# Queries of the expert router computed for two heads at a time in blocks 1, 2 and 3

## The edit

For blocks 1, 2 and 3 the queries of two heads are computed at once. A piece is now four of the eight row groups by 512 columns (still 1 MB), so a pair of heads takes two pieces, one tick apart, every 16 ticks; the second continues the sum in the same bank. Block 0 stays at one head and 256 columns. Blocks 2 and 3 no longer share a bank: block 3 uses bank 5. Queries, transposed queries and scores of a pair are copied 512 columns at a time. In the scratch tile `rt` the scores now lie where the queries lay, so the copy of a query waits until the heads before have been routed. Candidates and one-hot tiles move within `rt`.

```diff
--- before.py
+++ after.py
@@ -101,15 +101,31 @@
 AV_BANK = 6
 SU_BANK = 7
 
-ROUTE = ["query", "copy_q", "query_T", "copy_qT", "scores", "copy_scores", "top_1", "top_2", "best", "gate_exp",
-         "pick", "routed"]
+BOTH_BANK = 5
+ASK_AT = {"query": 0, "copy_q": 2, "query_T": 2, "copy_qT": 3, "scores": 3, "copy_scores": 4}
+CHOOSE_AT = {"top_1": 5, "top_2": 6, "best": 7, "gate_exp": 8, "pick": 8, "routed": 9}
 QUERY_LEAD = 16
 X_BUF, X_USE = (0, 1, 0, 2), (1, 1, 2, 1)
 MADE_WITH = {0: (0,), 1: (1,), 2: (2, 3)}
-STEP_AT = {"query": 0, "copy_q": 2, "query_T": 2, "copy_qT": 3, "scores": 3, "copy_scores": 4, "top_1": 5, "top_2": 6,
-           "best": 7, "gate_exp": 8, "pick": 8, "routed": 9}
 GRID = (2, 4)
 PASS_2_AT, LINEAR_AT, TURN_AT, STICK_1_AT = 1, 1, 26, 26
+
+
+def together(b):
+
+    return 2 if b else 1
+
+
+def ask(b, h, t):
+
+    late = together(b) - 1
+    out = [(t + half, ("query", (b, h, half))) for half in range(together(b))]
+    return out + [(t + at + late, (step, (b, h))) for step, at in ASK_AT.items() if step != "query"]
+
+
+def choose(b, h, t):
+
+    return [(t + at, (step, (b, h))) for step, at in CHOOSE_AT.items()]
 
 
 def tile_steps(i):
@@ -158,8 +174,7 @@
     take(4)
     plan += [("turn_x1", 0), ("copy_x1T", 0)]
     take(1)
-    for step in ROUTE:
-        plan.append((step, (0, 0)))
+    plan += [step for _, step in ask(0, 0, 0) + choose(0, 0, 0)]
     take(6)
     return plan, fill
 
@@ -263,10 +278,11 @@
         pairs += more + last
         pairs += stick((2,), t2, GRID[b])[0] if b == 0 else turned_rows(2, 1, GRID[b])
     heads = [(b, h) for h in range(1, PH)] + [(b + 1, 0)] * (b < NB - 1)
-    for r, head in enumerate(heads):
-        for step in ROUTE:
-            if head[0] in MADE_WITH or STEP_AT[step] > STEP_AT["copy_scores"]:
-                pairs.append((8 * (r + 1) - QUERY_LEAD + STEP_AT[step], (step, head)))
+    for r, (m, h) in enumerate(heads):
+        t = 8 * (r + 1) - QUERY_LEAD
+        if m in MADE_WITH and h % together(m) == 0:
+            pairs += ask(m, h, t)
+        pairs += choose(m, h, t)
     for at, step in sorted(pairs, key=lambda pair: pair[0]):
         if at >= 0:
             assert at < TICKS
@@ -288,7 +304,7 @@
     states = [(step, c) for c in range(2, 7) for step in ("su", "state")]
     for _, step in wins[0][1]:
         plan.append(step)
-        if step[0] in ("copy_q", "copy_qT"):
+        if step[0] in ("copy_q", "copy_qT") and step[1][0] == 0:
             left_over(plan, 2)
             plan += states[:2]
             states = states[2:]
@@ -416,13 +432,13 @@
 
         x1T_of = [x1T[:], x1T[:], x1T[:], stick_sb[:, 0:1024].rearrange("p (k t) -> p k t", k=KC)]
         held = stick_sb[:, 1024:3072].rearrange("p (h s n) -> p h s n", h=PH, s=2)
-        q_both = [rt[:, 0:256], rt[:, 0:256], stick_sb[:, 3072:3584]]
-        qT_both = [rt[:, 256:512], rt[:, 256:512], stick_sb[:, 3584:4096]]
-        sc = rt[:, 512:768].rearrange("p (s n) -> p s n", s=2)
-        sc2 = rt[:, 768:1024].rearrange("p (s n) -> p s n", s=2)
-        cand = rt[:, 1024:1280]
-        cand2 = rt[:, 512:768]
-        onehot = rt[:, 768:1280].rearrange("p (s k a) -> p s k a", s=2, k=TOPK)
+        q_both = [rt[:, 0:256], rt[:, 0:512], rt[:, 0:512], stick_sb[:, 3072:3584]]
+        qT_both = [rt[:, 512:768], rt[:, 512:1024], rt[:, 512:1024], stick_sb[:, 3584:4096]]
+        sc = rt[:, 0:512].rearrange("p (h s n) -> p h s n", h=2, s=2)
+        sc2 = rt[:, 512:768].rearrange("p (s n) -> p s n", s=2)
+        cand = rt[:, 768:1024]
+        cand2 = rt[:, 1024:1280]
+        onehot = rt[:, 512:1024].rearrange("p (s k a) -> p s k a", s=2, k=TOPK)
         gates = small[:, 0:256]
         top = small[:, 256:288].rearrange("p (s k) -> p s k", s=2)
         topf = small[:, 288:320].rearrange("p (s k) -> p s k", s=2)
@@ -479,7 +495,7 @@
                 sp_eng.dma_start(w_buf[g], w_v[:, :, COLS[g]:COLS[g] + 512]).then_inc(w_in_sem[g], 16)
 
             def load_piece(i):
-                step, (b, j) = PIECES[i]
+                step, (b, j) = PIECES[i][0], PIECES[i][1][:2]
                 if step == "mix":
                     src = wo_v[:, 2 * j:2 * j + 2, :]
                     dst = piece[i % WST].rearrange("p (k n) -> p k n", k=2)
@@ -487,8 +503,10 @@
                     src = w_v[:, j:j + 4, COLS[b]:COLS[b] + 512]
                     dst = piece[i % WST].rearrange("p (k n) -> p k n", k=4)
                 else:
-                    src = wq_v[:, :, j * QW:(j + 1) * QW]
-                    dst = piece[i % WST].rearrange("p (k n) -> p k n", k=KC)
+                    n = together(b)
+                    ks = slice(PIECES[i][1][2] * KC // n, (PIECES[i][1][2] + 1) * KC // n)
+                    src = wq_v[:, ks, j * QW:(j + n) * QW]
+                    dst = piece[i % WST].rearrange("p (k n) -> p k n", k=KC // n)
                 sp_eng.dma_start(dst, src).then_inc(piece_in[i % WST], 16)
 
             def load_ln(dst, first, done):
@@ -799,36 +817,42 @@
                                      x_sb[b][:, k * P:(k + 1) * P], ident[:])
                 mm.then_inc(x1T_done, 1)
 
-            def query(b, h):
-                n = PIECE_AT["query", (b, h)]
-                blocks = MADE_WITH[b]
-                if h == 0:
-                    pe.wait_ge(x1T_copied, blocks[-1] + 1)
+            def score_banks(b):
+                return [(m, bank[ROUTE_BANK if m < 3 else BOTH_BANK]) for m in MADE_WITH[b]]
+
+            def query(b, h, half):
+                n = PIECE_AT["query", (b, h, half)]
+                parts = together(b)
+                if h == 0 and half == 0:
+                    pe.wait_ge(x1T_copied, MADE_WITH[b][-1] + 1)
                     if b == 0:
                         pe.wait_ge(mix_used, 1)
-                if b or h:
-                    pe.wait_ge(sc_copied, b * PH + h)
+                if half == 0 and (b or h):
+                    pe.wait_ge(sc_copied, ORD["copy_scores", (b, h)] - 1)
                 pe.wait_ge(piece_in[n % WST], 16 * (n // WST + 1))
-                wq = piece[n % WST].rearrange("p (k n) -> p k n", k=KC)
-                for i, m in enumerate(blocks):
-                    for k in range(KC):
-                        mm = t.matmul(bank[ROUTE_BANK][:, i * QW:(i + 1) * QW], x1T_of[m][:, k, :], wq[:, k, :],
-                                      start=k == 0, stop=k == KC - 1)
+                wq = piece[n % WST].rearrange("p (k n) -> p k n", k=KC // parts)
+                for m, bk in score_banks(b):
+                    for k in range(KC // parts):
+                        mm = t.matmul(bk[:, 0:parts * QW], x1T_of[m][:, half * (KC // 2) + k, :], wq[:, k, :],
+                                      start=half == 0 and k == 0, stop=half == parts - 1 and k == KC // parts - 1,
+                                      skip_group_check=True)
                 mm.then_inc(q_done, 1)
 
             def query_T(b, h):
-                pe.wait_ge(q_copied, b * PH + h + 1)
-                for s in range(2 * len(MADE_WITH[b])):
-                    mm = t.transpose(bank[ROUTE_BANK][:, s * P:(s + 1) * P], q_both[b][:, s * P:(s + 1) * P], ident[:])
+                pe.wait_ge(q_copied, ORD["copy_q", (b, h)])
+                for m, bk in score_banks(b):
+                    for s in range(2 * together(b)):
+                        mm = t.transpose(bk[:, s * P:(s + 1) * P], q_both[m][:, s * P:(s + 1) * P], ident[:])
                 mm.then_inc(qT_done, 1)
 
             def scores(b, h):
-                pe.wait_ge(qT_copied, b * PH + h + 1)
+                pe.wait_ge(qT_copied, ORD["copy_qT", (b, h)])
                 if (b, h) == (0, 0):
                     pe.wait_ge(keys_in, 16)
-                for s in range(2 * len(MADE_WITH[b])):
-                    mm = t.matmul(bank[ROUTE_BANK][:, s * P:(s + 1) * P], qT_both[b][:, s * P:(s + 1) * P],
-                                  keys[:, h * QW + s % 2 * P:h * QW + (s % 2 + 1) * P], start=True, stop=True)
+                for m, bk in score_banks(b):
+                    for s in range(2 * together(b)):
+                        mm = t.matmul(bk[:, s * P:(s + 1) * P], qT_both[m][:, s * P:(s + 1) * P],
+                                      keys[:, h * QW + s * P:h * QW + (s + 1) * P], start=True, stop=True)
                 mm.then_inc(sc_done, 1)
 
             def values(g):
@@ -1050,17 +1074,22 @@
                                        bank[X1T_BANKS[b][i]][:].rearrange("p (k n) -> p k n", k=4), ACT.Copy)
                 ins.then_inc(x1T_copied, 1)
 
+            def score_banks(b):
+                return [(m, bank[ROUTE_BANK if m < 3 else BOTH_BANK][:, 0:together(b) * QW]) for m in MADE_WITH[b]]
+
             def copy_q(b, h):
-                act.wait_ge(q_done, b * PH + h + 1)
+                act.wait_ge(q_done, ORD["query", (b, h, together(b) - 1)])
                 if b or h:
-                    act.wait_ge(qT_done, b * PH + h)
```

(30 more changed lines are left out.)

## What the kernel has to compute

```python
def peer_ffn(x, w_query, sub_keys, expert_u, expert_v):
    xt = x.reshape(T, D)
    qry = (xt @ w_query).reshape(T, PEER_HEADS, 2, PEER_HALF)          # 8 heads, 2 halves of 128
    scores = jnp.einsum('thpc,hpnc->thpn', qry, sub_keys)              # 128 keys a half
    s_top, i_top = lax.top_k(scores, PEER_TOPK)                        # 16 of each half
    cand = s_top[:, :, 0, :, None] + s_top[:, :, 1, None, :]           # 16 x 16 sums
    best, pos = lax.top_k(cand, PEER_TOPK)                             # 16 of 256
    idx = jnp.take_along_axis(cand_idx, pos, axis=-1)
    gate = jax.nn.softmax(best, axis=-1)
    # per token: 8 x 16 = 128 expert rows u and v are gathered
    h = gelu(einsum('tkd,td->tk', expert_u[idx], x))
    out = einsum('tk,tkd->td', gate * h, expert_v[idx])
```

## Where the time went without the edit

| | before |
|---|---|
| median of the timed runs | 1578.4 us |
| profiled execution, its own time | 1572.79 us |
| its span | 1570.8 us |
| busy share: TensorE / VectorE / ScalarE / GpSimd | 82% / 71% / 37% / 39% |
| TensorE's mean granted clock | 0.95 |
| bytes moved, mean rate | 607.50 MB, 387 GB/s |
| share of the chain that ended last: TensorE / DMA | 41% / 39% |
| pieces of `w_query` loaded | 24 of 1024 KB |

### Profiler output for the unedited kernel

One profiled execution on the slowest core, in us unless ns is written; L12 is line 12 of the kernel. 1 busy time (PEld: TensorE's weight loads), 2 busy tenths in 40 slices (PEclk: granted clock), 3 DMA queues, 4 the chain that ended last, 5 costly groups with the idle time before them and its releaser, 6 DMA issues.

```text
span 1570.8 us, 12378 instructions
## 1 busy us (share of the span) xinstructions
PE 1289.1 (82%) x3588; PEld 625.1 (40%) x3588; DVE 1112.8 (71%) x2460; ACT 587.1 (37%) x1604; POOL 610.9 (39%) x529
## 2 busy tenths in 40 slices
PE   8997999979789899789676888778876777777775
PEld 3454455444345444444343344444422332232222
DVE  0226778967788777887897776787888866767644
ACT  0322323464456355443243333333333433333322
POOL 0001333445344344443344443444455354444440
PEclk9998999999899999999889999999989899999998
DMA  8446999999999999999999999999999999999995
GB/s 287 170 168 246 393 399 398 408 418 414 415 410 412 414 420 401 402 408 409 405 383 419 416 416 416 411 413 383 411 422 421 398 420 421 423 421 421 422 421 214
DMA packets 118900, 607.50 MB, mean 387 GB/s; under 512 B 11681, under 2 KB 37297, under 8 KB 53169
## 3 DMA queue, kind: packets, MB, share of 16 engines
q0 software_dynamic: 73728, 536.90, 83.1%
q1 hardware_dynamic: 45104, 69.82, 12.5%
HBM read 604.59 MB, written 2.10 MB: 386 GB/s over the span
## 4 chain that ended last, share of the span: by engine, by line
PE 41%; DMA 39%; DVE 9%; issue 5%; ACT 4%; POOL 2%; DVEq 0%; SPq 0%; POOLq 0%; ACTq 0%
DMA ring<-in_experts_dram,idx 38%; PE bank L847 18%; PE bank L815 5%; PE bank L617 4%; DVE ring L1331 3%; PE bank L646 3%; PE bank L787 2%; POOL ring L592 2%; PE bank L614 2%; PE bank L648 2%; DVE acc L1344 2%; DMA wst<-in_w_query_dram 2%; ACT small L1089 1%; ACT diag L1095 1%; PE bank L693 1%
## 5 line engine op out<-in xcount | busy, mean ns | idle before, releaser
L847 PE MATMUL bank<-ring,diag 128*128 128x512 f32 x1648 | 814.0, 638 | 232.2 <-ACT diag L1095 222.9
L592 POOL DMA_INDIRECT ring<-in_experts_dram,idx x512 | 608.0, 1187 | 929.7 <-PE bank L847 556.5
L847 PEld LDWEIGHTS bank<-ring,diag 128*128 128x128 f32 x1648 | 315.2, 201 | 662.9 <-ACT diag L1095 332.4
L1331 DVE CUSTOM_DVE_ANT_0 ring<-ring,linear_sb 128x1024 f32<-128x1024 f32 x256 | 309.8, 1222 | 167.1 <-DMA ring<-in_experts_dram,idx 166.0
L1331 DVE CUSTOM_DVE_ANT_0 ring<-ring,x_first 128x1024 f32<-128x1024 f32 x256 | 308.0, 1221 | 124.7 <-DMA ring<-in_experts_dram,idx 123.5
L1085 ACT ACTIVATE small<-small 128x2 f32<-128x2 f32 x256 | 52.1, 203 | 651.7 <-DVE small L1331 651.2
L1095 ACT ACTIVATE diag<-ident,small 128x128 f32<-128x128 f32 x412 | 148.4, 396 | 8.4
L1344 DVE SCALAR_TENSOR_TENSOR acc<-ring,small,acc 128x1024 f32<-128x1024 f32 x100 | 127.8, 1278 | 5.1 <-DVE small L1321 5.0
L1089 ACT ACTIVATE small<-small 128x1 f32<-128x1 f32 x512 | 122.8, 287 | 8.4
L900 ACT ACT_TABLE_LOAD x52 | 66.7, 1283 | 88.7 <-DVE small L1293 32.5
L815 PE MATMUL bank<-wst,x1T 128*128 128x256 f32 x384 | 89.1, 386 | 0.7 <-DMA wst<-in_w_query_dram 0.7
(11 more groups left out here) (181 smaller groups left out, 1008.0 us busy)
## 6 DMA issues: line engine op xcount, KB each, us to landing
wst<-in_w_query_dram SPq DMA_DIRECT2D x24, 1024.0 KB, 24.0
wst<-in_w_out_dram SPq DMA_DIRECT2D x12, 1024.0 KB, 11.0
ring<-in_w_in_dram SPq DMA_DIRECT2D x4, 2048.0 KB, 10.4
wst<-in_w_in_dram SPq DMA_DIRECT2D x8, 1024.0 KB, 13.6
ring<-in_experts_dram,idx POOLq DMA_INDIRECT x512, 12.1
ring<-in_xT_dram SPq DMA_DIRECT2D x4, 512.0 KB, 7.0
wst<-in_w_in_dram SPq DMA_DIRECT2D x4, 512.0 KB, 7.8
wst<-in_w_in_dram SPq DMA_DIRECT2D x1, 2048.0 KB, 9.2
```

The costliest lines, as they stand in the source:

```text
L592: g.indirect_dma_start(rows[s], None, experts, bass.IndirectOffsetOnAxis(ap=idx[:, col:col + 1], axis=0)).then_inc(landed[s], 16)
L847: mm = t.matmul(bank[n][:], diag[:, s, :], rows[s][:, D + n * 512:D + (n + 1) * 512], start=VALS[m] == (VALS[b * SLOTS - 1] if b else 0) + ...
L1331: ins = v.tensor_tensor_reduce(u, u, x_sb[b], 1.0, 0.0, ALU.mult, ALU.add, dots[:, s:s + 1])
```

## A guess before measuring

The prediction took gather transfers as the bound: 4.9 us saved by cheaper pieces and 1 us by lighter TensorE work, against perhaps 1 us lost at the opening, made about 5 us, 1578.4 to 1573 us, range 1563 to 1583.

## On the chip

The kernel needs nearly the same time, 0.45% more.

The changed kernel is slower. Its median is 1585.0 us (1578.7 to 1594.2, 20 runs) against 1578.1 us for the kernel before (1573.4 to 1584.0, 20 runs). The ratio is 1.0045, with a 95% interval of 1.0029 to 1.0060: 7 us, where 5 us less had been forecast.

A forecast was written before the change was run, and what follows sets the result against it.

The forecast's parts named there:

- Work removed from an engine therefore returns as waiting for a gather.: While expert rows are gathered, transfers are the bound: two data queues filled 100.9% of engine time between 780 and 1010 us.
- Since gathers hold the end, I count 1 us for all this: In blocks 1 to 3, slightly less TensorE multiply time, half as many weight loads and fewer copies save 1 us together.
- TensorE's sum of work: In blocks 1 to 3, 384 query multiplies of 256 columns (88.5 us) become 192 of 512 columns (86.4 us).
- Cheaper pieces: Query pieces of blocks 1 to 3: 2 KB runs cost 2.66 us per MB, saving 4.9 us; 8.7 us the ceiling.
- Opening: In block 0, copying a query waits for the preceding head's routing, which may hold up the opening by 1 us.
- The way to the other side: Two back-to-back piece loads every 16 ticks starve the eight-slot ring by 1.5 us at each of eight pairs: 1586 us.

## Review

### Why the prediction was wrong

The forecast was 1573 us, 5 us less than before, with a range of 1563 to 1583 us. Measured were 1585.0 us, 7 us more (ratio 1.0045, interval 1.0029 to 1.0060).

**The main cause.** All work is laid into ticks of some 5 us, in each of which two gathers land in the ring, the eight buffers of the gathered rows. For each pair of heads the change puts the second half of the queries one tick later than a single head's query had been. With only the halves put back (the second half on its old tick, the first eight ticks before it) and all the rest of the change kept, the kernel took 1574.4 us, ratio 0.9986 (0.9971 to 1.0001). With the halves also eight ticks apart but each one tick later, it took 1587.3 us, ratio 1.0050 (1.0033 to 1.0068). Both halves move between these two. The second half is the likely one of them: in six kernels with all their multiplies it was one tick late in the three that lost time and on its old tick in the three that regained the time, with the halves one tick apart and eight ticks apart in each group.

The first tick of a block, tick 0, has idle TensorE time in front of the first value multiply, which waits for VectorE to empty the banks. At the start of block 2 this was 6.31 us in the kernel of 1587.3 us, whose granted clock fell to 0.50 in it, and in the kernel before the query filled it. In the changed kernel the first half fills it, and the second half adds 6.9 us in tick 1, which has no such idle time. In tick 17 of block 1 the second half came behind 3.8 us of attention values of the mixer, and put another 3.65 us in front of the expert values. In ticks 1 to 4 of block 2 the ring's rows were freed 12.5 to 16.8 us after their dot product in the changed kernel, and 6.2 to 10.1 us after it in the kernel before. Gathers started late, and over the profiled span 81 us were without transfers, after 69. That last link is read from the traces and was not tried by itself. With the two halves next to each other and the second on its old tick, releases in block 2 were as late (15.3, 12.4 and 12.1 us in ticks 1 to 3) and the median was that of the kernel before.

**The step that failed: "Work removed from an engine therefore returns as waiting for a gather."** I took two queues that filled 100.9% of a stretch as proof that TensorE could not set the end. From it followed "Since gathers hold the end, I count 1 us for all this": the sum had TensorE's amount of work in it and nothing for the tick in which the work stands, and that tick was worth more than all its terms. A share summed over 230 us hides stalls of 2 us, and the ring closes the loop: values late, slots late, gathers late. With half of the query multiplies of blocks 1 to 3 left out, some 40 us of TensorE's time, the kernel before went from 1578.3 to 1571.9 us (ratio 0.9953, 0.9937 to 0.9970): most of the removed work did return as waiting, but 6.4 us of it did not. The Trainium skill, "Perfetto Trace Analysis", section "Identifying the Most-Contended Engine", would have the most-contended engine optimised first, calls the occupancy of the 16 DMA engines misleading and would have HBM utilization in its place, and warns that matmul busy time is no good measure of TensorE's headroom. Both warnings agree with these runs: the transfers stood at 95 to 101% and TensorE at 82% busy in both profiles, and moving a load of TensorE by one tick cost 7 us.

**TensorE's sum of work.** Forecast: 88.5 us of multiplies exchanged for 86.4. All query multiplies took 118.0 us before and 119.2 us after, so the sum hardly changed, as forecast. It was beside the point: the change moved the time by where the work stands.

**Cheaper pieces.** Forecast from two packet sizes: 2.66 us of transfer time per MB at 2 KB, 4.9 us saved. Between 780 and 1010 us the loads' queue cost 2.70 us per MB (2.95 before), and over the span its packets' time, summed from the trace, went from 197.1 to 192.9 us. In the kernel with the halves put back it went to 192.2 us, the forecast 4.9 us. The term was right in size. Whether it reaches the end is not shown. At the changed ticks it did not: with the shape of the pieces undone and the ticks kept, the kernel took 1584.2 us, ratio 1.0030 (1.0015 to 1.0045), not above the changed kernel, and the gathers' own packets took 1309.9 us after the change and 1304.6 us before. With the halves on their old ticks the kernel's interval (0.9971 to 1.0001) allows any gain from none to 4.6 us. The Trainium skill, "DMA: Bandwidth & Descriptors", section "Specifications", has transfers at line rate from 512 B. Both run lengths lie above that, and the trace still shows a difference of some 8% between 1 KB and 2 KB.

**Opening.** Forecast: 1 us, since the copy of a block 0 query waits for routing. The first dot product was 1.2 us later in the profiled execution, and the first gather already as late. But the kernel with the halves put back has the same opening and its first dot product at 153.2 us, 0.2 us later than before, and the other traces with this opening lie between 153.6 and 154.3 us. So the number fits single executions, and no trace shows the forecast wait as its cause.

**The way to the other side** named 1586 us, by back-to-back loads that starve the ring. The number was near and the mechanism was not it: with the two halves and their loads still one tick apart, but the second half on its old tick, the kernel took 1577.0 us, ratio 0.9991 (0.9977 to 1.0004).

**What stays open.** How the 7 us divide between the starts of blocks and the mixer's ticks was not tried. With the halves eight ticks apart, each one tick late, releases in the middle of block 2 were short again (10.4, 7.2 and 7.3 us in ticks 17 to 19, after 17.3, 14.0 and 14.1 in the changed kernel) and the time stayed at 1587.3 us, which speaks for block 1 and the starts of blocks. The first pair of each block stayed late in every run, so its price is not known. Block 0, which holds such a pair at tick 48, took 0.2 to 5.4 us more than before in single traces, but the kernel before with half of its query multiplies left out took 2.8 us more there with no pair at all, so this can't be told from scatter. With half of the multiplies left out the changed kernel was still 5.1 us above its control, where a cost in proportion to the second half's length would have left about 3.5 us; the two intervals of some 0.17% each way, 2.7 us, do not separate these.

### What to carry to other kernels

When every engine follows one planned order, a piece of work has a price that depends on the place it stands in: look, in the trace, at what stands before and behind it on that engine, above all at a wait it now fills. Before calling a kernel bound by transfers, ask what frees the buffers they land in, and count the stretches in which the transfers pause. To test a reordering, first move the work back to its old places with all else kept; here one line of the plan gave back the whole difference.

### What the runs showed that was not expected

- One tick (about 5 us) in the place of both halves of a pair's queries, each 3.4 or 6.9 us of multiplies, changed a 1580 us kernel by 12.9 us between the medians of two otherwise equal kernels (by some 10 us between their ratios to the kernel before).
- In 6.31 us of idle time TensorE's granted clock fell to 0.50 (1.2 GHz), and the eight instructions behind it took 5.90 us, where eight took 3.70 us at 1.00. The price of the wait was a third more than its length.
- The 24 pieces of 1 MB landed in a median of 16.8 us where 16 of them had 2 KB runs, and of 24.0 us where all had 1 KB runs (with half of the pieces' multiplies left out: 16.3 and 25.0 us; with 1 KB runs at the changed ticks: 21.0 us). The landing time fell by 30%, part of it perhaps by the ticks, though transfer time per MB fell by only some 8%.
- Fewer and wider multiplies left TensorE's busy time where it was: 118.0 us for 512 instructions before, 119.2 us for 320 after (128 of them, block 0's, still 256 columns wide).
